# Splitting, norm sums and S5 output rearranged in two stages of a hybrid decoder step

**Profile.** The page is one execution under the profiler, slowest core; times in us unless marked ns, Lnnn a source line. Parts: engine busy times, 40 slices in busy tenths (PEclk is TensorE's granted clock), DMA queues, the critical chain, the costliest instruction groups (busy, mean ns, idle before and its releaser), DMA issues. The chain is left out here.

```text
span 685.1 us, 15464 instructions; the slowest of 8 cores (676.1 to 685.1 us)
## 1 busy us (share of the span) xinstructions
PE 624.5 (91%) x6583; PEld 566.3 (83%) x6583; DVE 340.9 (50%) x723; ACT 226.2 (33%) x561; POOL 106.6 (16%) x107
## 2 busy tenths in 40 slices
PE   6999967959899999996999998899989999999996
PEld 5567946859798989996899888787889499999996
DVE  6889995356555765315849494655230211110001
ACT  4403530644423262126454645233311241110100
POOL 6620130042223322404102000000000000000000
PEclk9999975979899999997999999998899999999999
DMA  8612421121101331013202007000975469888820
GB/s 209 166 61 44 131 59 62 56 99 48 38 32 47 99 94 50 31 24 94 60 3 61 3 8 248 3 2 25 312 289 190 133 188 306 293 291 291 297 88 32
DMA packets 31843, 78.21 MB, mean 114 GB/s; under 512 B 6182, under 2 KB 15536, under 8 KB 31648
## 3 DMA queue, kind: packets, MB, share of 16 engines
q1 hardware_dynamic: 30976, 76.29, 35.4%
q0 software_dynamic: 800, 0.95, 0.6%
HBM read 74.37 MB, written 2.26 MB: 112 GB/s over the span
## 5 line engine op out<-in xcount | busy, mean ns | idle before, releaser
L640 PE MATMUL ps<-regA_ra,more_ra 128*128 128x344 f32 (+1 forms) x288 | 95.5, 331 | 4.5 <-DVE regH_ra L1184 4.5
L641 PE MATMUL ps<-regH_ra,more_ra 128*128 128x344 f32 (+1 forms) x288 | 93.9, 326 | 0.0
L642 PE MATMUL ps<-regA_ra,regW_ra 128*128 128x344 f32 (+1 forms) x288 | 93.8, 326 | 0.0
L640 PEld LDWEIGHTS ps<-regA_ra,more_ra 128*128 128x128 f32 x288 | 56.0, 195 | 5.1 <-issue 4.9
L641 PEld LDWEIGHTS ps<-regH_ra,more_ra 128*128 128x128 f32 x288 | 55.8, 194 | 0.4 <-issue 0.2
L642 PEld LDWEIGHTS ps<-regA_ra,regW_ra 128*128 128x128 f32 x288 | 55.7, 193 | 0.0
L2458 DVE TENSOR_TENSOR s_mem<-ps,s_mem 128x132 f32<-128x132 f32 x24 | 7.0, 295 | 92.0 <-PE ps L2236 78.4
L601 POOL TENSOR_TENSOR more_ra<-regW,cst 128x1024 fp32r<-128x1024 f32 x12 | 22.7, 1893 | 144.8 <-PE ps L642 96.1
L1192 DVE RECIPROCAL acc<-acc 128x344 f32<-128x344 f32 (+2 forms) x12 | 23.6, 1965 | 41.9 <-ACT acc L886 41.7
L1614 PE MATMUL ps<-regA 64*64 64x64 f32 (+1 forms) x972 | 35.9, 225 | 3.7 <-DVE regA L1991 2.6
L1614 PEld LDWEIGHTS ps<-regA 64*64 64x64 f32 (+1 forms) x972 | 32.0, 138 | 7.6 <-DVE regA L1991 2.9
(11 more groups left out here) (480 smaller groups left out, 1267.7 us busy)
## 6 DMA issues: line engine op xcount, KB each, us to landing
regA<-wst_in SPq DMA_DIRECT2D x40, 512.0 KB, 5.1
regH<-wst_in SPq DMA_DIRECT2D x40, 512.0 KB, 5.1
regW<-w_in_in SPq DMA_DIRECT2D x27, 512.0 KB, 4.1
feat<-wst_in SPq DMA_DIRECT2D x8, 384.0 KB, 7.4
s_mem<-scr_h SPq DMA_DIRECT2D x24, 96.0 KB, 3.1
s_mem<-scr SPq DMA_DIRECT2D x20, 96.0 KB, 3.4
regA<-xT_in SPq DMA_DIRECT2D x2, 688.0 KB, 9.9
regA<-xT_in SPq DMA_DIRECT2D x1, 1376.0 KB, 16.5
```

The source lines that it names most:

```text
L640: pe.matmul(bank[:, 0:bw(b)], hi, in_hi[:, k, blk(b)], start=(k == 0), stop=False)
L641: pe.matmul(bank[:, 0:bw(b)], hi, in_lo[:, k, blk(b)], start=False, stop=False)
L642: ins = pe.matmul(bank[:, 0:bw(b)], lo, in_hi[:, k, blk(b)], start=False, stop=(k == KT - 1))
```

**Old kernel.**

| what | before |
|---|---|
| median of 2 runs | 698.79 us (690.61 and 706.97) |
| the profiled execution's own time | 687.34 us |
| its span on the slowest core | 685.1 us (cores 676.1 to 685.1) |
| TensorE busy | 624.5 us, 91% |
| VectorE, ScalarE, GpSimd busy | 340.9, 226.2, 106.6 us |
| granted TensorE clock, mean of a core | 0.947 to 0.957 |
| 105 to 120 us: TensorE busy, clock | 13.52 us, 0.58 |
| 137 to 155 us: TensorE busy, VectorE busy, clock | 10.25 us, 10.16 us, 0.72 |
| 476 to 508 us: TensorE busy, VectorE busy, clock | 27.25 us, 12.30 us, 0.84 |

**Computes.**

```python
h = rmsnorm(x, norm_mix)
z = h @ w_in                       # q k v gates of two recurrences, and s_u for S5
q, k = l2norm(q), l2norm(k)        # per head of 64, after conv and silu
...                                # gated DeltaNet, mLSTM: stage two
ys = s5_ssm(s_u, ...)              # S5 as local Toeplitz products plus carried states
s5_out = zg * sigmoid(zg @ w_glu + b)        # zg = gelu(ys)
x = x + concat([dn_out, ml_out, s5_out]) @ w_out
x = x + cross_attn(rmsnorm(x, norm_x), K, V) # K, V from rmsnorm(mem, norm_mem) @ w_xk, w_xv
x = x + square(relu(rmsnorm(x, norm_ff) @ w_ff1)) @ w_ff2
y = rmsnorm(x, norm_final)
```

**Patch.** In the first stage:
- `LO` (low parts of the input) for column blocks 0 and 1 moves from behind tile 14 to behind tile 12; block 2 stays.
- A new piece `W0` behind tile 13 splits the first wide weight on ScalarE and VectorE; GpSimd splits the other eleven.
- `Y_` computes both 64-row halves of S5's rounds 1 and 2 in alternation, into two banks.
- The head norms of `j >= 3` use three banks, one for each column block; `yo(2)` and `gl` wait for the roots whose bank they share. For `j == 1` the head norm comes one tile later.

In the third stage:
- VectorE adds the squares of features 1 to 6 into the first tile; TensorE multiplies that sum and the last tile by ones (two products a norm, where there were eight).
- VectorE adds up the memory's squares in three halvings; TensorE has one product. The root comes one tile earlier, and so do reciprocal and scaling.
- The first output product starts with the first of six mixed tiles, and the spread norms are released in two halves.

```diff
-                 (11, 2): [("HI", b) for b in range(NB)],                  (14, 2): [("LO", b) for b in range(NB)], ...
+                 (11, 2): [("HI", b) for b in range(NB)], (14, 2): [("LO", 2)], ...
-                    at_ = (n + 3, 2) if is_own(n) and is_own(n + 1) else (n + 1, 2)
+                    at_ = (n + 3 + (j == 1), 2) if is_own(n) and is_own(n + 1) else (n + 1, 2)
         then(12, 2, "R", 3)
+        then(12, 2, "LO", 0)
+        then(12, 2, "LO", 1)
+        then(13, 2, "W0")
+        def l2_bank(i, b):
+            return ps[6 + i % 2] if i < 3 else (ps[6], ps[7], bank_of(at("gl", 0)))[b]
...
 (GpSimd, weights)
+                    if i == 0:
+                        continue
 (TensorE, wide tiles)
-                        pe.wait_ge(sem("win_lo"), i + 1)
+                        pe.wait_ge(*((sem("win_lo"), i) if i else (sem("first_lo"), 1)))
 (TensorE, Y_)
-                    bank = fill("Y", r, h)
+                    if r and h:
+                        return
+                    halves_ = (0, 1) if r else (h,)
+                    at_ = {half: fill("Y", r, half) for half in halves_}
...
+                        for half in halves_:
+                            pe.matmul(a[half], Toep[:, half, s, :], U2[:, 2 * s + half, 0:NS], start=True, stop=False)
                         for c in range(2):
-                            ins = pe.matmul(a, CL[e, c, s, 1:LP, :], X[e, c, s, 0:NS], start=False, stop=(c == 1))
+                            for half in halves_:
+                                e = slice(64 * half, 64 * half + 64)
+                                ins = pe.matmul(a[half], CL[e, c, s, 1:LP, :], X[e, c, s, 0:NS], start=False, stop=(c == 1))
...
 (TensorE, LS_)
-                            pe.wait_ge(sem("l2_root"), i - 1)
+                            pe.wait_ge(sem("l2_root"), i - 1 if i < 3 else max(i - 2, 3))
 (ScalarE)
+                def W0_():
+                    act.wait_ge(sem(f"w{FIRST_SPLIT % 3}"), 16 * (FIRST_SPLIT // 3 + 1))
+                    act.wait_ge(sem("xs"), 4)
+                    act.activation(win_hi[0], ring[FIRST_SPLIT % 3], ACT.Copy).then_inc(sem("first_hi"), 1)
 (VectorE)
-                    dve.wait_ge(sem("gemm"), turn(FIRST_SPLIT - 1, 2) + 1)
+                    dve.wait_ge(sem("gemm"), turn(FIRST_SPLIT - 1 if b == 2 else 2, 2) + 1)
+                def W0_():
...
+                    dve.tensor_tensor(win_lo[FIRST_SPLIT % 3], w, win_hi[0], ALU.subtract).then_inc(sem("first_lo"), 1)
 (third stage, TensorE)
-                def norm(r, k):
-                    pe.wait_ge(sem("n_sq"), r * KT + k + 1)
-                    ins = pe.matmul(ps[7][:, 0:TO], ones, sq[:, k, :], start=(k == 0), stop=(k == KT - 1))
...
+                def norm(r):
+                    pe.wait_ge(sem("n_sum"), (r + 1) * (KT - 2))
+                    pe.matmul(ps[7][:, 0:TO], ones, sq[:, 0, :], start=True, stop=False)
+                    pe.wait_ge(sem("n_sq"), (r + 1) * KT)
+                    pe.matmul(ps[7][:, 0:TO], ones, sq[:, KT - 1, :], start=False, stop=True).then_inc(sem("n_ps"), 1)
-                pe.wait_ge(sem("mix_done"), 6)
                 for n in range(KT):
-                    if n == 5:
-                        pe.wait_ge(*evacuated3(3))
-                        pe.wait_ge(sem("m_sq"), 2)
-                        for k in range(KT):
-                            ins = pe.matmul(ps[6][:, 0:NMEM], ones, msq[:, k, :], start=(k == 0), stop=(k == KT - 1))
-                        ins.then_inc(sem("m_ps"), 1)
+                    if n == 4:
+                        pe.wait_ge(sem("m_sum"), 3)
+                        pe.matmul(ps[1][:, 0:NMEM], ones, msq[:, 0, :], start=True, stop=True).then_inc(sem("m_ps"), 1)
+                    if n == 6:
+                        pe.wait_ge(sem("m_root"), 1)
...
+                        if n == 0:
+                            pe.wait_ge(sem("mix_done"), k + 1)
 (third stage, VectorE)
+                def sum_square(r, n):
+                    dve.wait_ge(sem("n_sq"), r * KT + n + 1)
...
+                    dve.tensor_tensor(sq[:, 0, :], sq[:, 0, :], sq[:, n, :], ALU.add).then_inc(sem("n_sum"), 1)
+                def residuals(r, first, n):
+                    residual(first + n, n)
+                    if n >= 2:
+                        sum_square(r, n - 1)
...
-                    if n == 6:
+                    if n == 5:
                         dve.wait_ge(sem("m_root"), 1)
...
-                    residual(O_OUT + n, n)
+                    residuals(0, O_OUT, n)
+                    if n == 1:
+                        dve.wait_ge(sem("m_sq"), 2)
+                        for k, half_ in enumerate((4, 2, 1)):
...
+                            dve.tensor_tensor(msq[:, 0:half_, :], msq[:, 0:half_, :], msq[:, half_:2 * half_, :], ALU.add).then_inc(sem("m_sum"), 1)
```

More of the change, by code:

```diff
@@ L256, in build @@
                   "bc_in h0_in own_zero us_zero toep_zero toep_in angle trig bl cl fp fa fv xs ext_ready conv_ready "
-                  "win_hi win_lo in_hi in_lo silu_ready glu_w gelu glu_done sqr_ready l2_ps l2_root gate_out cell_in carry_zero r_act r_dve cnew_ready hend_ready out_s scr_in pad_in mem_out y_out").split():
+                  "win_hi win_lo first_hi first_lo in_hi in_lo silu_ready glu_w gelu glu_done sqr_ready l2_ps l2_root gate_out cell_in carry_zero r_act r_dve cnew_ready hend_ready out_s scr_in pad_in mem_out y_out").split():
             sem(n)
@@ L291, in build @@
                  (10, 2): [("y1", k) for k in range(4)] + [("y1s", 0), ("y1s", 1)],
-                 (11, 2): [("HI", b) for b in range(NB)],                  (14, 2): [("LO", b) for b in range(NB)], (17, 2): [("yo", 0)], (18, 0): [("yo", 1)], (18, 1): [("yo", 2)], (19, 0): [("yo", 3)],
+                 (11, 2): [("HI", b) for b in range(NB)], (14, 2): [("LO", 2)], (17, 2): [("yo", 0)], (18, 0): [("yo", 1)], (18, 1): [("yo", 2)], (19, 0): [("yo", 3)],
                  (19, 1): [("yos", 0)], (21, 0): [("GE", 0)],
@@ L600, in _ @@
                         pool.wait_ge(sem("gemm"), turn(n - 2, 2) + 1)
+                    if i == 0:
+                        continue
                     pool.tensor_tensor(win_hi[i % 2], ring[n % 3], ones[:, 0:1].to_broadcast([P, KT * P]), ALU.mult).then_inc(sem("win_hi"), 1)
-                    pool.wait_ge(sem("win_hi"), i + 1)
+                    pool.wait_ge(sem("win_hi"), i)
                     pool.tensor_tensor(win_lo[n % 3], ring[n % 3], win_hi[i % 2], ALU.subtract).then_inc(sem("win_lo"), 1)
@@ L734, in Y_ @@
                     s0, s1 = ROUND[r]
-                    e = slice(64 * h, 64 * h + 64)
                     for s in range(s0, s1):
-                        a = bank[:, (s - s0) * NS:(s - s0 + 1) * NS]
-                        pe.matmul(a, Toep[:, h, s, :], U2[:, 2 * s + h, 0:NS], start=True, stop=False)
+                        a = {half: bank[:, (s - s0) * NS:(s - s0 + 1) * NS] for half, bank in at_.items()}
+                        for half in halves_:
+                            pe.matmul(a[half], Toep[:, half, s, :], U2[:, 2 * s + half, 0:NS], start=True, stop=False)
                         for c in range(2):
-                            ins = pe.matmul(a, CL[e, c, s, 1:LP, :], X[e, c, s, 0:NS], start=False, stop=(c == 1))
-                    ins.then_inc(sem("fp"), 1)
+                            for half in halves_:
+                                e = slice(64 * half, 64 * half + 64)
+                                ins = pe.matmul(a[half], CL[e, c, s, 1:LP, :], X[e, c, s, 0:NS], start=False, stop=(c == 1))
+                                if c == 1 and s == s1 - 1:
+                                    ins.then_inc(sem("fp"), 1)
                 def y1(q):
@@ L757, in yo @@
                     bank = fill("yo", q)
+                    if q == 2:
+                        pe.wait_ge(sem("l2_root"), 6)
                     pe.wait_ge(*emptied(at("y1", 3)))
@@ L774, in gl @@
                     bank = fill("gl", i)
+                    pe.wait_ge(sem("l2_root"), len(L2))
                     pe.wait_ge(sem("glu_w"), 16)
@@ L787, in LS_ @@
                         if i >= 2:
-                            pe.wait_ge(sem("l2_root"), i - 1)
-                        pe.matmul(ps[6 + i % 2][:, 0:cols.stop - cols.start], heads, acc[:, cols],
+                            pe.wait_ge(sem("l2_root"), i - 1 if i < 3 else max(i - 2, 3))
+                        if j >= 3 and b == 2:
+                            pe.wait_ge(*emptied(at("y1s", 1) if j == 3 else at("yo", 2)))
+                        pe.matmul(l2_bank(i, b)[:, 0:cols.stop - cols.start], heads, acc[:, cols],
                                   start=True, stop=True).then_inc(sem("l2_ps"), 1)
@@ L885, in LS_ @@
                         act.wait_ge(sem("l2_ps"), i + 1)
-                        act.activation(acc[:, cols], ps[6 + i % 2][:, 0:cols.stop - cols.start], ACT.Sqrt,
```

(71 more changed lines are left out.)

**Estimate beforehand.** The prediction took TensorE, 91% busy and following its queue in order, as the bound. First stage 11 us plus third stage 10 us made 21 us from 687 to 691 us; it took 18: 671 us, likely 659 to 687.

**Outcome.** Faster: a run takes 3.2% less time than it did.

The kernel got faster: 666.79 us median (664.29 to 687.26, 11 runs) against 690.1 us (686.05 to 709.84, 10 runs). The ratio is 0.9684, 95% interval 0.9658 to 0.971; it leaves out the slower executions of both kernels, in which some cores show a lower granted clock (0.914 to 0.920 on two cores in those of 676.2 and 685.05 us). The profiled execution took 664.69 us, with a span of 662.9 us on the slowest core (658.0 to 662.9), 22.2 us less than before.

The account below looks back on a forecast made before the run.

Parts of the forecast that it names:

- The S5 outputs: First stage: 64-row products alternating between the two row halves may overlap, estimated to save 2.5 us over five steps.
- The third bank: First stage, head-norm sums: a third bank takes away nearly all of TensorE's 3.6 us wait for ScalarE's roots.
- The first wide product: First stage: its 4.5 us wait for low parts shrinks by about 3.5 us, not all.
- the later head norm: First stage: of 5.7 us waited before the head-norm sums, placing one later saves about 1.5 us.
- The term of 3.5 us for the low parts: First stage: two thirds of them and the weight's split move into VectorE's idle time, saving about 3.5 of 4.5 us.
- a mere cost of 1 us: First stage: the first wide weight's split, moved earlier into VectorE's idle time, is again 1 us long.
- The third stage: Fewer products with ones, a shorter memory norm, less waiting and an earlier first output product: together 10 us.
- 12 products with ones: Third stage, behind its head: part of 18 of 24 products left out at 0.23 us each, 4.1 us in all.
- the first output product: Third stage: starting it earlier gives about 1 us.
- The term for the memory: Third stage: the memory norm's root comes sooner, so about 1.9 of the 2.2 us wait before the memory keys goes.
- The discount: Whole kernel: some of the summed 21 us turns into other waits, so only 18 us are taken.
- The feared loss: Low parts and weight split delay convolution and evictions; TensorE waits at low clock, eating the third stage's gain: 692 us.

**Why the prediction was right, and which of its terms were not.**

**The main cause.** TensorE follows one queue and is its own bottleneck, so work taken from it and waits taken away went straight into the time. As means of the eight cores, TensorE's stretches became shorter by 3.9 us (S5 outputs), 3.0 us (to the first wide product), 4.3 us (wide tiles), 6.9 us (head of stage three) and 2.8 us (rest of stage three); with 0.7 us in the second stage, which wasn't changed, that is 21.6 us. The measured ratio of 0.9684 (0.9658 to 0.971) is 21.8 us of 690.1 us. The prediction was 671 us, 659 to 687; 666.79 us was measured. That 21.6 us is so close to the 21 us to which the single gains were added up is in part luck: single terms missed by up to 3.5 us, some up and some down.

**The S5 outputs**, forecast at 2.5 us, gave 3.9 us. The mechanism was as forecast: 64-row products that alternate between the upper and lower row half overlap, eight records in 0.72 us where four took 0.71, and a step of both halves takes 1.29 us where it took 2.12. With the halves put back one after the other this stretch took 3.3 us more and the first wide product came 2.9 us later. The Trainium skill says so in "TensorE: Matmul & The Clock Gate", Part 3: weight loads and products in different row groups of the array run at the same time. By that rule, the trace agrees; two groups cost what one did.

**The third bank**, forecast at nearly all of the 3.6 us that TensorE waited for ScalarE's roots, did that: with two banks the wait was 3.5 us again and the wide tiles took 4.5 us longer, of which 2.7 us remain on the two cores whose clock was the same as with three.

**The first wide product**, forecast 3.5 us earlier by the low parts and 1.5 us by the later head norm, together 5 us, came 3.0 us earlier, and both terms were mis-sized. The later head norm took away a wait of 3.3 us for ScalarE's square, which all eight cores had (at most 0.8 us is left there, and at most 1.2 us for a weight is new). The term of 3.5 us for the low parts gave nothing at this place: TensorE waited 4.1 to 5.3 us for the first wide product before and 4.9 to 5.5 us after. The forecast took "idle time of VectorE" as all that the moved work needs. TensorE now waits for the low part of the first wide weight, and two things hold this up: ScalarE, whose queue is full, begins the split only 2 us after the weight has landed (138.69 against some 136.6 us), and VectorE's subtraction takes 2.34 us, since GpSimd's instruction runs until 141.10 us.

Nor is that wait where the value of the early low parts lies. With low parts and split as before, but all the rest of the change, the first wide product started no later (0.9 us earlier), and the wide tiles took 10.2 us longer: VectorE's low parts, 18.0 us long beside GpSimd, held up a convolution, and GpSimd's next instructions held up that and a later one. TensorE waited for the square behind the first, 7.7 us on the five cores where GpSimd's instructions fell into it and 2.1 to 2.6 us on the other three, and 3.5 to 3.7 us on all eight for an eviction behind the second. With the low parts early and only the weight's split given back to GpSimd the first wide product came 4.6 us later, as GpSimd's first instruction took 7.82 us in place of 1.89. So the two moves are worth 9.3 us together in the finished kernel. Once the low parts are early, 4.6 us hang on the split, which the prediction counted as a mere cost of 1 us; how the 9.3 us divide otherwise isn't shown, since it is the early low parts that get in GpSimd's way (with late ones its first instruction took 1.88 to 2.25 us). The parts put back one by one add up to more than the change brought, as an earlier wide product makes late low parts dearer: GpSimd's next split, which follows TensorE, then falls into VectorE's convolution. The later head norm was not put back alone; what is said of it rests on the traces before and after.

**The third stage**, forecast at 10 us, gave 9.7 us, 6.9 us of them in its head, up to the memory keys. These came with or without the first stage's changes: alone, the head took 22.9 us against 22.8. The 12 products with ones that lie behind the head were forecast at 0.23 us each, 2.8 us, and the stretch lost 2.6 us on seven of eight cores. In the head TensorE was busy for 5.6 us less and idle for 1.3 us less. Of the busy time 4.4 us are counted products (six of the 18 left out, and 3.0 us of the memory's norm). Of the waits, the one of 1.4 us before the first output product is gone (forecast 1 us). The term for the memory was mis-sized: of 2.2 us of wait before the memory keys 1.9 us were to go, 1.1 us went, and a new wait for the memory's sum took 1.3 us in the mean (0 to 2.9 us), so that the memory's waits together gave nothing. It hangs on the landing of the memory, behind which come ScalarE's squares and VectorE's adds, 4.4 us: on four cores the memory lands 7.0 to 7.5 us after its issue and the wait is 0 to 0.5 us, on the other four it lands after 8.8 to 9.2 us and the wait is 1.6 to 2.9 us. Put back alone, the memory's norm cost 5.3 us at a clock of about 0.80, some 3 us of which are not clock. The sums of the other squares and the earlier first output product were not put back alone.

**The discount.** From a sum of 21 us the prediction took off 3 us, since "some will turn into other waits". They did (4.9 us for the weight, 2.8 us for the memory), but what lay behind them paid for it: the wide tiles gained 4.3 us where 3.6 were counted, and the S5 outputs 3.9 for 2.5. The feared loss, low parts and split ahead of convolution and evictions, came out the other way for the convolution, which they delay more when put back. For the split it is part of the truth: ScalarE, with evictions and a head norm ahead of it, begins it 2 us late.

**What to carry to other kernels.**

Where one engine is the bottleneck and follows its queue, cut two traces at the same pieces of its work and compare stretches; waits alone mislead, as here the first wide product waited 4.5 us before and 4.9 us after on the slowest core, which hid a value of 9.3 us. Before moving work into an engine's idle time, look which engine it excludes while it runs: a VectorE subtraction of two SBUF tiles and a GpSimd instruction do not overlap. Products that use half of the rows should alternate between the halves, as was done here with one bank for each half.

**What was not expected of the hardware.**

VectorE's instructions with two inputs from SBUF, and its copies, exclude those of GpSimd, and the one that loses can lose several times in a row: GpSimd's 1.89 us instruction took 7.82 us while VectorE ran 128x344 subtractions back to back, and a VectorE copy of three columns (0.17 us) took 2.26 us beside a GpSimd one. Not all of VectorE's instructions do: a reciprocal of 128x132 took 0.97 us beside GpSimd's and 0.98 us without. In the changed kernel the 1.09 us of the weight's subtraction took 2.34 us. The Trainium skill, "SBUF — State Buffer", section "SBUF: two separate sides", has the port pair of these two engines as an exclusive lock, held for the full instruction by whichever starts first; of VectorE's instructions, those with two SBUF inputs (against a GpSimd instruction that reads SBUF) or in a 2-port mode take it. The trace agrees, with 2.34 us in place of 1.09 for the two-input subtraction and an unchanged reciprocal, and adds that a run of instructions on one side can keep the other out until it ends. An experiment that lets GpSimd wait for VectorE here was not run.

The same work of the third stage, from the memory keys to the end, took very different times with the granted clock: 174.6 us on seven of eight cores after the change, 189.3 to 194.9 us on a second chip in four profiled executions, at 0.87 to 0.91. It isn't a matter of the chip alone. On the third chip, in the one execution with only the split given back to GpSimd, four cores took 174.6 to 176.2 us at 0.99 and the other four 197.6 to 200.9 us at 0.84 to 0.86. What lowers the clock of some cores and not of others isn't shown.
